# Feed-forwards: order of the last down groups, who writes the first input tiles, dummy products in the waits, and who writes x after the second norm

## The diff under test

The four down groups of the last pair are of 1, 2, 4 and 4 tiles. At the start of a feed-forward ScalarE writes input tiles 0, 1, 4 and 5 and VectorE 2, 3, 6 and 7 (before: 0 to 3 and 4 to 7), and TensorE's waits and those of the right-hand sums follow. After the down part of each feed-forward but the last TensorE runs 20 products whose result nobody reads, and after an output projection 6; they stand ahead of `end_stage`. Ahead of the first feed-forward ScalarE instead of VectorE writes x, tile by tile with the squares. In the first feed-forward the sums of group 2 come before the inverse root.

```diff
 DOWN_GROUPS = [(q, range(sum(sizes[:n]), sum(sizes[:n + 1])))
-               for q, sizes in enumerate([(4, 4, 2, 1)] * 4) for n in range(4)]
+               for q, sizes in enumerate([(4, 4, 2, 1)] * 3 + [(1, 2, 4, 4)]) for n in range(4)]
...
+            act.wait_ge(*ln.scaled.posted())
             for j in range(DT):
-                act.wait_ge(*x_written.take())
+                act.activation(K.x[:, j, META:T2], total[:, j, :], ACT.Identity, bias=col("ln2_b", j)).then_inc(*x_written.post())
+                act.wait_ge(*x_written.posted())
                 K.rms.square(act, j)
...
-        def write_x(dve):
-            for j in range(DT):
-                dve.tensor_scalar(K.x[:, j, META:T2], total[:, j, :], K.col("ln2_b", j), None, ALU.add).then_inc(*x_written.post())
-                if j >= 2:
-                    K.rms.add(dve, j - 1)
+        def add_squares(dve):
+            for j in range(1, DT - 2):
+                K.rms.add(dve, j)
...
-            eng.wait_ge(*first_ready.take(few))
+            eng.wait_ge(*first_ready.take(2))
+            eng.wait_ge(*second_ready.posted())
             eng.tensor_tensor(out=t[:, 0], in0=x[:, 0:few, hi], in1=x[:, 0:few, lo], op=ALU.subtract).then_inc(*t_ready.post())
...
+            if not last:
+                idle_products(K, 7, 20)
...
-                for j in range(few):
+                for j in (0, 1, few, few + 1):
                     act.activation(xg[:, j, :], K.x[:, j, t0:T2], ACT.Copy, scale=K.col(gain, layer * DT + j)).then_inc(*x_half.post())
...
-                for j in range(few, DT):
+                for j in (2, 3, few + 2, few + 3):
                     dve.tensor_scalar(xg[:, j, :], K.x[:, j, t0:T2], K.col(gain, layer * DT + j), None, ALU.mult).then_inc(*rms.hn_ready.post())
...
                 if first is not None and q == 0:
+                    products.vector_sums(dve, 2, 32, 4)
                     rms.inverse_root(dve)
...
@@ out_projection @@
         stream_linear(K, pe, DT, lambda k: y[:, k, t0:T2], n_in, T2 - t0, ready, free, x_ready=x_ready)
+        idle_products(K, 7, 6)
```

More of the change, by code:

```diff
@@ L2407, in _ @@
             dve.wait_ge(*ln.scaled.posted())
-        def write_x(dve):
-            for j in range(DT):
-                dve.tensor_scalar(K.x[:, j, META:T2], total[:, j, :], K.col("ln2_b", j), None, ALU.add).then_inc(*x_written.post())
-                if j >= 2:
-                    K.rms.add(dve, j - 1)
-        swiglu(K, "ffn1_norm_2", 0, xg, spare=(flat(ln.sq[:, :, :]), flat(K.moe[:, :, :]), flat(total[:, :, :])), write_x=write_x, hn_here=hn_here)
+        def add_squares(dve):
+            for j in range(1, DT - 2):
+                K.rms.add(dve, j)
+        swiglu(K, "ffn1_norm_2", 0, xg, spare=(flat(ln.sq[:, :, :]), flat(K.moe[:, :, :]), flat(total[:, :, :])), add_squares=add_squares, hn_here=hn_here)
 class RmsOfX:
@@ L2539, in sums @@
         if right is not None:
-            eng.wait_ge(*second_ready.posted())
+            eng.wait_ge(*first_ready.take(2))
             eng.wait_ge(*t1_ready)
@@ L2652, in right_sums, with swiglu @@
     eng.tensor_tensor(out=t[2], in0=second[:, :, lo], in1=t[1], op=ALU.subtract).then_inc(*done.post())
-def swiglu(K, gain, layer, first=None, last=False, spare=(), write_x=None, hn_here=None):
+def swiglu(K, gain, layer, first=None, last=False, spare=(), add_squares=None, hn_here=None):
     nc, block, bank = K.nc, K.block, K.bank
@@ L2686, in x11 @@
                 def x11(k):
[L2687 to L2690, removed]
+                    if g == 0:
+                        pe.wait_ge(*(x_half if first is None and k < 2 else rms.hn_ready).take())
                     return xg[:, k, 0:H]
@@ L2694, in x21 @@
                     if g == 0:
-                        pe.wait_ge(*rms.hn_ready.take())
+                        pe.wait_ge(*(x_half if first is None and k < 2 else rms.hn_ready).take())
                     return xg[:, few + k, 0:H]
@@ L2756, in _ @@
                            lambda: dve.wait_ge(*hn_here.take(few)))
-                write_x(dve)
+                add_squares(dve)
             if first is None:
@@ L2775, in _ @@
                 dve.tensor_tensor(out=s[:, :, :], in0=blocks(), in1=r, op=ALU.mult).then_inc(*g_scaled.post())
-                if q + 1 < half:
+                if q + 1 == half:
+                    products.vector_sums(dve, FFT, 16 * FFT, len(down[0][1]))
+                elif first is None or q:
                     products.vector_sums(dve, 2 * q + 2, 16 * (2 * q + 2), 4)
-                else:
-                    products.vector_sums(dve, FFT, 16 * FFT, len(down[0][1]))
                 dve.wait_ge(*g_scaled.posted())
```

## The computation

```python
h = h + 0.5 * swiglu(rms_norm(h, ffn1_norm[layer]), ffn1_w_in[layer], ffn1_w_out[layer])
hn = rms_norm(h, mix_norm[layer])
...                                  # even layer: sparse attention and retention, odd layer: window attention and pooling
h = h + y
h = h + 0.5 * swiglu(rms_norm(h, ffn2_norm[layer]), ffn2_w_in[layer], ffn2_w_out[layer])
```

## Where the time went without the edit

| what | value |
|---|---|
| median of 3 runs | 2820.29 us (2819.88 to 2822.23) |
| profiled execution | 2818.21 us, its span 2816.4 us |
| PE busy | 2727.2 us, 97% of the span |
| VectorE busy | 1342.1 us, 48% |
| chain that ended last, share of PE | 81% |
| first 20 matmuls of the feed-forward that begins at 2038.28, 2260.23 and 2598.24 us | 6.57, 6.54 and 5.40 us |
| first 8 matmuls of the even and of the odd mixer | 5.36 and 5.46 us; 8 later ones 3.67 us |
| PE idle before the first feed-forward's products with left sums, for VectorE | 0.9 us, once |
| four idle products in the odd mixer (L821) | 0.97 us |

### Profiler output for the unedited kernel

How to read it: one execution, slowest core, us unless ns; L and a number is a source line. 1 busy time by engine, 2 the same in 40 slices (tenths; PEclk the granted TensorE clock), 3 DMA queues, 4 the chain that set the end, 5 groups by cost and what they waited for, 6 DMA issues and landing times.

```text
span 2816.4 us, 43438 instructions
## 1 busy us (share of the span) xinstructions
PE 2727.2 (97%) x17855; PEld 1924.6 (68%) x17856; DVE 1342.1 (48%) x2792; ACT 431.5 (15%) x868; POOL 192.7 (7%) x244
## 2 busy tenths in 40 slices
PE   8999999999999999999998999999999999998998
PEld 7967778733333333333335999777799999976998
DVE  2645441222232232223225876452387687645885
ACT  1232420211111111111112000122110010013100
POOL 0000000000000000000001220000022012000220
PEclk9999999999999999999999999999999999998999
DMA  5133235579999999999997445322244444431440
GB/s 215 62 108 108 102 127 224 209 301 429 428 429 429 429 428 428 429 428 428 429 428 307 152 160 182 121 102 87 90 150 177 153 150 155 176 145 61 173 157 16
DMA packets 50013, 655.62 MB, mean 233 GB/s; under 512 B 6000, under 2 KB 8192, under 8 KB 10960
## 3 DMA queue, kind: packets, MB, share of 16 engines
q1 hardware_dynamic: 45408, 638.71, 56.6%
q0 software_dynamic: 3312, 13.80, 1.4%
q10 hardware_dynamic: 1152, 1.05, 0.1%
HBM read 652.49 MB, written 1.05 MB: 232 GB/s over the span
## 4 chain that ended last, share of the span: by engine, by line
PE 81%; DMA 13%; DVE 3%; ACT 1%; issue 1%; DVEq 0%; SPq 0%; ACTq 0%; PEldq 0%
PE bank L348 67%; DMA weight_ring<-weight_stream 12%; PE bank L2089 2%; PE bank L1156 2%; PE bank L2081 1%; PE bank L2103 1%; PE bank L2123 1%; PE bank L2111 1%; DVE mlstm_qk L1529 0%; DMA first_weight_ring<-weight_stream 0%; PE bank L3352 0%; PE bank L2881 0%; PE bank L3331 0%; PE bank L2096 0%; PE bank L716 0%
## 5 line engine op out<-in xcount | busy, mean ns | idle before, releaser
L348 PE MATMUL bank<-weight_ring,expert_x_slots_t 128*64 128x512 f32 x2048 | 458.9, 598 | 9.9 <-DMA weight_ring<-weight_stream 9.9
L348 PEld LDWEIGHTS bank<-weight_ring,expert_x_slots_t 128*64 128x64 f32 x2048 | 139.3, 137 | 324.2 <-issue 276.4
L348 PE MATMUL bank<-x,first_weight_ring 128*128 128x256 f32 x1248 | 285.8, 385 | 16.3 <-DMA first_weight_ring<-weight_stream 8.6
L348 PEld LDWEIGHTS bank<-x,first_weight_ring 128*128 128x128 f32 x1248 | 237.6, 192 | 55.8 <-issue 17.7
L348 PE MATMUL bank<-weight_ring,expert_hidden_slots_t 128*64 128x512 f32 x1024 | 233.8, 598 | 0.0
L2259 DVE TENSOR_SCALAR expert_gate_part<-bank 128x512 f32<-128x512 f32 x32 | 22.1, 692 | 377.1 <-PE bank L348 377.1
L348 PE MATMUL bank<-ffn_x_sums,ffn_left_sums 128*128 128x136 f32 (+1 forms) x1408 | 191.1, 279 | 0.9 <-DVE ffn_left_sums L2530 0.9
L348 PE MATMUL bank<-ffn_x_gained,weight_ring 128*128 128x136 f32 (+1 forms) x1408 | 182.2, 283 | 9.5 <-ACT ffn_x_gained L2723 7.9
L348 PE MATMUL bank<-ffn_x_gained,ffn_left_sums 128*128 128x136 f32 (+1 forms) x1408 | 190.3, 278 | 0.0
L348 PEld LDWEIGHTS bank<-ffn_x_gained,weight_ring 128*128 128x128 f32 x1408 | 173.4, 194 | 11.3 <-issue 10.6
L348 PEld LDWEIGHTS bank<-ffn_x_sums,ffn_left_sums 128*128 128x128 f32 x1408 | 175.4, 191 | 1.7 <-DVE ffn_left_sums L2530 1.3
(11 more groups left out here) (670 smaller groups left out, 3564.5 us busy)
## 6 DMA issues: line engine op xcount, KB each, us to landing
weight_ring<-weight_stream SPq DMA_DIRECT2D x276, 2048.0 KB, 17.1
first_weight_ring<-weight_stream SPq DMA_DIRECT2D x27, 2048.0 KB, 7.6
ple_gate_w<-in_ple_gate_w POOLq DMA_DIRECT2D x1, 4096.0 KB, 17.3
first_weight_ring<-weight_stream SPq DMA_DIRECT2D x4, 512.0 KB, 12.2
x<-x_t SPq DMA_DIRECT2D x2, 512.0 KB, 7.0
out_t<-x ACTq DMA_DIRECT2D x8, 128.0 KB, 2.0
c_ret_ret_q<-const_ret_q POOLq DMA_DIRECT2D x1, 544.0 KB, 5.1
c_ret_ret_k<-const_ret_k POOLq DMA_DIRECT2D x1, 544.0 KB, 5.8
```

What stands on the lines that cost most here:

```text
L348: ins = K.nc.tensor.matmul(out, lhsT, rhs, start=start, stop=stop)
```

## Timing with the edit

Change in run time: +0.41%.

The changed kernel takes 2829.06 us, the median of 8 runs (2826.88 to 2831.78), against 2818.52 us (2812.61 to 2822.23, 8 runs) for the kernel before in the same comparison: ratio 1.0041, 95% interval 1.0032 to 1.0050. It is slower by some 10.5 us. The profiled execution has a span of 2828.1 us, 11.7 us more than before.

What follows compares the result with a forecast made beforehand. TensorE was taken to bound every feed-forward. The terms, 9.9 + 1.5 + 5.0 - 1.4 - 1.4 + 0.9 - 0.9, summed to +13.6 us, taken as 12.7: 2833 us, range 2825 to 2838.

Steps and rivals of the forecast that it cites:

- the clock survived some of the waits: TensorE's waits for group 13's sums: some might leave the clock full, so 12.7 us was taken instead of 13.6.
- the odd mixer: Mixer before the last feed-forward: 0.6 us gained before it; six products after its projection delay 1.25 us, gain almost nothing.
- The main cause: Last pair, group 13: TensorE waits for VectorE's sums, 9.9 us in three feed-forwards, about 1.5 in the last.
- The clock after the waits: After each 3.3 us wait in three feed-forwards: the clock halves, about 1.65 us lost each, 5 us more.
- The ends of the feed-forwards: VectorE starts on the banks 1.4 us sooner; kept only in the last, since 20 idle products hold the other barriers.
- Small terms: First feed-forward: group 2's earlier sums save 0.9 us of waiting.
- the strongest way to the other side: VectorE reaches group 13's sums in time; waits and their clock loss fall away, the rest gives about 2817.5 us.

## Review

### Why the prediction was right, and where it missed

The prediction was 2833 us, slower by 12.7 us; measured were 2829 us, slower by 10.5 us by the medians and by 11.7 us in the profiled execution. The terms of the prediction add up to 13.6 us, and 12.7 was taken in case the clock survived some of the waits. It survived none of the three in the profiled execution: nearly all of the 2 us between 13.6 and 11.7 lie in the odd mixer, below.

**The main cause was the one forecast.** Small groups were put where VectorE has its longest duty. With only the order of the last four down groups put back to 4, 4, 2, 1 tiles, the kernel took 2813.80 us, 0.15% less than the kernel before instead of 0.41% more; with only that order changed in the kernel before, it took 2826.08 us, 0.34% more. With all the dummy products (matmuls of constants whose result nobody reads) taken out of the changed kernel, it took 2827.39 us, the same 0.41% more as with them. Before VectorE can form the sums for the second group of the last pair it must write the third pair into x and add its squares. It did so in 5.57 us (2241.23 to 2246.80). TensorE had 11 matmuls to do meanwhile, 2.55 us by the time of one (0.232 us), where it had 36 in the old order, 8.3 us. Waits of 3.3 us in three feed-forwards and 1.5 us in the last were forecast, and 3.22 to 3.23 and 1.32 us measured. VectorE works through its program in order, and the page TensorE: Matmul & The Clock Gate of the Trainium skill, section "Architectural detail: the array is 16× 32×32, not 1× 128×128", calls its queue strict FIFO; the traces agree, since the sums of that group start 0.35 to 0.36 us after the start of the last add of squares in each version.

**The clock after the waits** was forecast to cost 5 us. The granted clock fell to 0.50 in or after each of the three, for some 3.4 us, and with 12 dummy products in each wait it stayed at 1.00 and the three feed-forwards became 4.6 us shorter together; that kernel took 2822.27 us, 0.20% more than before instead of 0.41%. Mechanism and size were right here, with some luck: of nine such waits in the three kernels that have them unfilled, eight were followed by a fall and one was not.

**The ends of the feed-forwards.** The large groups at the end were to free VectorE 1.4 us sooner, but only the last feed-forward, which has no dummy products after it, was to keep it. The last matmul and the end of x there, by the timelines, of the kernel before:

```profile
2806.82 0.39 PE L348 MATMUL bank<-ffn_h_sums,weight_ring 128*128 128x128 f32 x2
2806.95 0.42 DVE L2621 TENSOR_TENSOR ffn_blocks<-ffn_blocks,bank 128x256 f32<-128x256 f32 x1 [3.38 <-ACT ffn_blocks L2609]
...
2810.09 0.49 DVE L2803 TENSOR_TENSOR x<-x,ffn_silu 128x128 f32<-128x128 f32 x2
```

and of the changed kernel:

```profile
2805.36 0.71 PE L348 MATMUL bank<-ffn_h_sums,ffn_left_sums 128*128 128x128 f32 x4 [1.32 <-DVE ffn_left_sums L2530]
...
2818.62 0.42 DVE L2622 TENSOR_TENSOR ffn_blocks<-ffn_blocks,bank 128x256 f32<-128x256 f32 x1 [7.11 <-PE bank L348]
...
2819.31 1.06 PE L348 MATMUL bank<-ffn_h_sums,weight_ring 128*128 128x128 f32 x8
...
2821.76 0.49 DVE L2805 TENSOR_TENSOR x<-x,ffn_silu 128x128 f32<-128x128 f32 x2
```

From the end of TensorE's work to the end of VectorE's it is 3.37 us before (2807.21 to 2810.58) and 1.88 us after (2820.37 to 2822.25): 1.5 us sooner. It pays for the wait of 1.32 us in that feed-forward, so the last stretch is as long as before. The other three have 20 dummy products ahead of the barrier that ends the stage, and after the second feed-forward they hold it to 2268.7 where x was written by 2266.2. The start of the next stage came 0.9 us later than before (1.1 forecast), and its first products, at full clock now, gave back 1.0 to 1.5 us (1.35 to 1.8 forecast). The 20 products took 4.63 us, as forecast, though the figure that the forecast named for it, 0.97 us for four, would give 4.85.

**The step that missed is the odd mixer.** By the prediction's terms, 1.7 us were to be gained at its beginning and 1.25 us lost to the six dummy products at its end, so that it would be 0.45 us shorter. It came out 2.46 us shorter (115.75 to 113.29 us), though those six products cost 1.7 us: the last feed-forward's first product came 2.81 us after the end of the last write to x, and 1.13 us in the kernel before. The gain is that of three stretches at the low clock that are gone or shorter. One was forecast (5.46 to 3.93 us for the mixer's first 8 matmuls). The second was not: eight instructions after a pause of 0.99 us ahead of the attention. By the chain of waits (start us, length us, what) of the kernel before:

```profile
2536.58 3.60 PE bank L348 x8
2540.18 0.97 PE bank L821 x8
```

and of the changed kernel:

```profile
2549.41 1.99 PE bank L348 x8
2551.40 0.89 PE bank L821 x8
```

Eight instructions took 3.60 us there before, at a granted clock of 0.50, and 1.99 us after, at 1.00, as the windows (PEclk third from the end) of the kernel before and of the changed one show:

```profile
2537.00:2539.00 2.00, 2.00 (x6) 1.64 (x5) 0.00 (x0) 0.00 (x0) 0.00 (x0) 0.50 0.00 0
...
2550.00:2552.00 2.00, 2.00 (x14) 1.84 (x13) 0.00 (x0) 0.00 (x0) 0.00 (x0) 1.00 0.00 0
```

The pause ahead of them is the same in both. The third lies 10 us further on in the attention: the clock was at 0.50 for some 6.8 us there before (to 2557.3) and for some 3.4 us after (to 2567.6), and the same work, from the product that starts at 2541.08 to the one at 2557.64 and after the change from 2552.22 to 2567.86, took 16.56 and 15.64 us, another 0.9 us. The three kernels with these dummy products (the changed one, that with the order put back and that with the waits filled) have an odd mixer of 113.2 to 113.3 us and the three without them 115.8 to 116.3 us, so this goes with the dummies; why products over 50 us earlier change it stays open.

**Small terms.** In the first feed-forward the sums of group 2 come before the inverse root, and the wait of 0.9 us for them is gone from the trace, as forecast. Moving the writing of x to ScalarE delayed nothing: TensorE's products that add up the squares begin at 1538.89 us, and at 1538.91 before.

**The rest of the change.** As the strongest way to the other side the prediction named that VectorE would be in time for the sums after all, and gave 2.8 us below the kernel before for what is left. The kernel with the order put back came out 3.0 us below it by the medians, but the two are not the same sum: 1.4 of the 2.8 us are the earlier end of the last feed-forward, which goes away with the order. Without them the prediction's terms leave 1.4 us, and the odd mixer's 2 us that they lacked (113.32 us in this kernel) account for the rest. That the numbers agree is luck.

### What to carry to other kernels

The order of work on the bounding engine also sets the time that its helper has. Before groups are reordered, add up what the helper must do, in its program order, between two groups' sums, and put the largest groups there: here 1.5 us gained at the end of a feed-forward cost a wait of 3.2 us, and about 1.5 us of low clock after it, in the middle. Dummy products ahead of a barrier delay all who wait at it: 20 of them held it for 2.5 us here. Inside a wait that TensorE has anyway they were free: 12 of them, 2.8 us in a wait of 3.2 us, delayed nothing and kept the clock. And a table of waits that shrinks is no gain by itself when the time has only become busy.

### What the hardware showed that was not expected

A pause of nearly the same length is followed by a fall of the clock in one execution and not in another. With the dummy products of the change taken out, the pause of 3.23 us in the second feed-forward left the clock at 1.00, as its windows show:

```profile
2245.00:2247.00 2.00, 1.84 (x15) 1.84 (x16) 1.97 (x6) 0.00 (x0) 0.00 (x0) 1.00 1.01 434
2247.00:2249.00 2.00, 2.00 (x20) 2.00 (x19) 1.97 (x4) 0.00 (x0) 0.00 (x0) 1.00 0.57 238
```

while the changed kernel fell after 3.23 us at that place. A pause of 1.90 us ahead of the second feed-forward was followed by the low level in the kernel before (3.79 us for 16 instructions); 1.62 us were not with the dummy products out:

```profile
2040.73 2.21 PE L348 MATMUL bank<-ffn_x_gained,weight_ring 128*128 128x136 f32 x16 [1.62 <-ACT ffn_x_gained L2722]
```

and neither were 1.87 us ahead of the last feed-forward in that kernel. Short pauses are not safe either. Ahead of the first feed-forward's products all six kernels pause for 1.61 or 1.62 us, and in five of them the clock falls 1.0 to 1.5 us after the products begin. The changed kernel and the one with the order put back run the same program up to there, and yet their windows from some 1.6 us after that start read:

```profile
1527.00:1529.00 2.00, 2.00 (x9) 2.00 (x10) 1.38 (x3) 2.00 (x5) 0.00 (x0) 0.50 0.88 221
...
1529.00:1531.00 2.00, 2.00 (x9) 1.23 (x9) 1.39 (x4) 2.00 (x5) 0.00 (x0) 1.00 1.03 254
```

The page TensorE: Matmul & The Clock Gate of the Trainium skill, section "What's actually happening", says that the same kernel shows different numbers of cold matmuls, those at the low clock, in different runs; these two executions of one program agree. So the price of one pause of 3.2 us was nothing once and mostly about 1.4 to 1.7 us. Once it was more: with the order of the groups alone changed, the clock stayed at 0.50 from 1728.3 to 1735.1 us, twice as long, after the first feed-forward's wait. It follows that the price isn't fixed, and 5 us of clock for three such pauses is an expectation, not a constant.
